# TensorE's waits of an attention slot moved in front of its scores

**Profiler page.** How to read it: one execution, slowest core, us unless ns; L and a number is a source line. 1 busy time by engine, 2 the same in 40 slices (tenths; PEclk the granted TensorE clock), 3 DMA queues, 4 the chain that set the end, 5 groups by cost and what they waited for, 6 DMA issues and landing times.

```text
span 1255.5 us, 20533 instructions; the slowest of 8 cores (1237.2 to 1255.5 us)
## 1 busy us (share of the span) xinstructions
PE 1051.0 (84%) x6352; PEld 485.3 (39%) x6352; DVE 698.1 (56%) x984; ACT 567.7 (45%) x1009; POOL 404.1 (32%) x431
## 2 busy tenths in 40 slices
PE   1898478877999787976889999897699989949995
PEld 1443233433444333433434444343344434424442
DVE  2436845786674355478856636557667463263304
ACT  3555253655664334545465543354555442243210
POOL 0233235232343345422333334553233343200003
PEclk9999778987999988989889999899699999979998
DMA  8823189444486847932347554263123224823431
GB/s 219 215 57 71 26 220 193 192 100 103 101 183 120 153 106 175 274 132 101 101 102 179 158 147 139 100 253 134 34 101 135 86 75 114 313 85 111 158 135 68
DMA packets 29866, 171.67 MB, mean 137 GB/s; under 512 B 4288, under 2 KB 4288, under 8 KB 16192
## 3 DMA queue, kind: packets, MB, share of 16 engines
q1 hardware_dynamic: 23184, 129.32, 29.2%
q0 software_dynamic: 6576, 41.03, 19.8%
HBM read 173.62 MB, written 37.75 MB: 168 GB/s over the span
## 4 chain that ended last, share of the span: by engine, by line
PE 61%; DVE 17%; DMA 8%; issue 8%; ACT 3%; POOL 1%; DVEq 1%; SPq 0%; POOLq 0%; ACTq 0%
PE pd L449 18%; PE pd L454 13%; PE pd L431 6%; PE pt L387 4%; DVE RR L659 4%; PE pd L420 4%; PE pd L444 4%; DMA WS<-w_down 3%; DMA WS<-w_gb 3%; PE po L400 3%; PE pd L439 3%; PE pz L376 3%; PE pd L423 2%; DMA ATB<-x 2%; DVE ST L583 1%
## 5 line engine op out<-in xcount | busy, mean ns | idle before, releaser
L659 DVE TENSOR_TENSOR_SCAN RR<-pz,RR,MSK 128x512 f32<-128x512 f32 x192 | 235.6, 1269 | 152.0 <-ACT pz L487 149.8
L760 POOL TENSOR_TENSOR AA<-RR 128x1024 bf16<-128x1024 f32 (+3 forms) x160 | 266.2, 1664 | 5.7 <-DVE RR L659 0.6
L454 PE MATMUL pd<-WS,ATB 128*128 128x512 bf16 x1024 | 235.5, 386 | 12.4 <-DMA WS<-w_down 10.6
L449 PE MATMUL pd<-H,WS 128*128 128x512 bf16 x1024 | 236.0, 388 | 2.6 <-ACT H L517 2.5
L487 ACT ACTIVATE pz<-pz 128x512 f32<-128x512 f32 (+3 forms) x320 | 151.6, 514 | 139.2 <-PE pz L376 139.2
L718 DVE TENSOR_TENSOR ATB<-pd,HB 128x512 bf16<-128x512 f32 x128 | 88.1, 689 | 121.5 <-ACT HB L547 121.4
L431 PE MATMUL pd<-HT,WS 128*128 128x512 bf16 x512 | 130.6, 408 | 26.3 <-DMA WS<-w_gb 11.8
L454 PEld LDWEIGHTS pd<-WS,ATB 128*128 128x128 bf16 x1024 | 97.3, 99 | 132.4 <-issue 22.7
L494 ACT ACTIVATE AS<-pt 128x1024 bf16<-128x1024 bf16 (+3 forms) x160 | 144.0, 900 | 6.4 <-PE pt L387 6.4
L449 PEld LDWEIGHTS pd<-H,WS 128*128 128x128 bf16 x1024 | 98.2, 99 | 122.6 <-issue 12.2
L547 ACT ACTIVATE HB<-pd 128x512 f32<-128x512 f32 x128 | 76.4, 597 | 134.9 <-PE pd L449 129.8
(11 more groups left out here) (85 smaller groups left out, 967.8 us busy)
## 6 DMA issues: line engine op xcount, KB each, us to landing
WS<-wbf SPq DMA_DIRECT2D x54, 1024.0 KB, 5.0
wbf<-WS SPq DMA_DIRECT2D x22, 1024.0 KB, 8.4
WS<-wbf SPq DMA_DIRECT2D x20, 768.0 KB, 6.1
WS<-w_up POOLq DMA_DIRECT2D x12, 1024.0 KB, 8.8
WS<-w_down POOLq DMA_DIRECT2D x12, 1024.0 KB, 11.3
WS<-w_gb POOLq DMA_DIRECT2D x12, 768.0 KB, 9.8
X<-x SPq DMA_DIRECT2D x16, 512.0 KB, 9.0
out<-X SPq DMA_DIRECT2D x16, 512.0 KB, 8.3
```

The lines of the kernel that those rows point to most:

```text
L449: i = e.matmul(bank(u), wblk(u, 8 * (a % 4) + k), H2[:, k, :], start=k == 0, stop=k == 7)
L454: i = e.matmul(bank(u), AT[:, 8 * (j % 4) + f, a * 128:(a + 1) * 128], wblk(u, 4 * f, 512), start=j % 4 == 0 and f == 0, stop=j % 4 == 3 a ...
L659: e.tensor_tensor_scan(out=r[:, hd, c0 + 1:513], data0=PZ[(2 * n + hd) % 3][:, c0:512], data1=MSK[:, 0:512 - c0], initial=1.0 if t["diag"] ...
L760: e.tensor_tensor(out=AA[n % 3][:, :, c0:512], in0=r[:, :, c0:512], in1=r[:, :, c0 + 1:513], op=ALU.subtract).then_inc(su_d, 1)
```

**Timings so far.**

| | before |
|---|---|
| median of three runs | 1258.33 us |
| the profiled execution: its own time / span | 1257.02 / 1255.5 us |
| spans of the 8 cores | 1237.2 to 1255.5 us |
| granted TensorE clock of the slowest core, mean | 0.926 |
| PE (TensorE matmul) busy | 1051.0 us, 84% |
| DVE (VectorE) busy | 698.1 us, 56% |
| ACT (ScalarE) busy | 567.7 us, 45% |
| POOL (GpSimd) busy | 404.1 us, 32% |
| chain that ended last | PE 61%, DVE 17%, DMA 8%, issue 8%, ACT 3% |

**Computes.**

```python
h = rmsnorm(x, g_pre_mix)                                   # x: (8, 2048, 1024)
u_pool, q, k, v = split(h @ w_in)                           # 8 heads of 64
y_pool = multiscale_pool(u_pool, w_pool_mix, pool_scale) @ w_br_pool
# stick-breaking attention, strictly causal, blocks of 128 queries
z = q @ k.T * 64 ** -0.5
log_1mb = where(mask, log_sigmoid(-z), 0)
tail = reverse_cumsum(log_1mb) - log_1mb
attn = where(mask, exp(log_sigmoid(z) + tail), 0)
y_sb = (attn @ v) @ w_br_sb
g = sigmoid(h @ w_gate + b_gate)
x = x + rmsnorm((g[:D] * y_pool + g[D:] * y_sb) @ w_out, g_post_mix)
h2 = rmsnorm(x, g_pre_mlp)
x = x + rmsnorm(relu(h2 @ w_up) ** 2 @ w_down, g_post_mlp)
```

**Modification.** TensorE's part of a slot is rewritten. All its waits now stand ahead of the scores: the scores' own (`da`, `sc_d`), the transposes' (`ev_d`, `su_d`) and those of the value products (`ot_d` and `da`, in the slots whose value step opens a head pair or a panel). The value products' wait for `ev_d` at k + 1 (k = n - 3) is gone; the one ahead of the scores asks for m = n - 2, the same number. The matmuls, their order and their signals are unchanged, as are the other engines.

```diff
             def attend(n):
+                m, k = n - 2, n - 3
                 if n < NST:
-                    t = STEPS[n]
-                    p, hp, q, c, c0 = t["p"], t["hp"], t["q"], t["c"], t["c0"]
+                    p = STEPS[n]["p"]
                     if n == 0 or STEPS[n - 1]["p"] != p:
                         e.wait_ge(da, ACTS[("K", p, 3, 0)])
                     if n:
                         e.wait_ge(sc_d, 2 * n - 1)
+                if m > 0:
+                    e.wait_ge(ev_d, min(m, NST))
+                if 0 <= m < NST:
+                    e.wait_ge(su_d, m + 1)
+                if 0 <= k < NST and STEPS[k]["first"]:
+                    if STEPS[k]["grp"]:
+                        e.wait_ge(ot_d, STEPS[k]["grp"])
+                    if STEPS[k]["hp"] == 0:
+                        e.wait_ge(da, ACTS[("V", STEPS[k]["p"], 3, 0)])
+                if n < NST:
+                    t = STEPS[n]
+                    hp, q, c, c0 = t["hp"], t["q"], t["c"], t["c0"]
                     for hd in range(2):
...
                     i.then_inc(qk_d, 1)
-                m = n - 2
                 if 0 <= m < NST:
-                    t = STEPS[m]
-                    e.wait_ge(su_d, m + 1)
-                    if m:
-                        e.wait_ge(ev_d, m)
                     for hd in range(2):
...
                     i.then_inc(tr_d, 1)
-                m = n - 3
-                if 0 <= m < NST:
-                    t = STEPS[m]
+                if 0 <= k < NST:
+                    t = STEPS[k]
                     hp, q, c, b0 = t["hp"], t["q"], t["c"], t["c0"] // 128
-                    e.wait_ge(ev_d, m + 1)
-                    if t["first"] and t["grp"]:
-                        e.wait_ge(ot_d, t["grp"])
-                    if t["first"] and t["hp"] == 0:
-                        e.wait_ge(da, ACTS[("V", t["p"], 3, 0)])
                     for b in range(b0, 4):
```

More of the change, by code:

```diff
@@ L378, in attend @@
                     i.then_inc(qk_d, 1)
-                m = n - 2
                 if 0 <= m < NST:
-                    t = STEPS[m]
-                    e.wait_ge(su_d, m + 1)
-                    if m:
-                        e.wait_ge(ev_d, m)
                     for hd in range(2):
-                        for b in range(t["c0"] // 128, 4):
+                        for b in range(STEPS[m]["c0"] // 128, 4):
                             i = e.transpose(PT3[:, hd, b * 128:b * 128 + 128], AA[m % 3][:, hd, b * 128:b * 128 + 128], IDN[:])
                     i.then_inc(tr_d, 1)
-                m = n - 3
-                if 0 <= m < NST:
-                    t = STEPS[m]
+                if 0 <= k < NST:
+                    t = STEPS[k]
                     hp, q, c, b0 = t["hp"], t["q"], t["c"], t["c0"] // 128
-                    e.wait_ge(ev_d, m + 1)
-                    if t["first"] and t["grp"]:
-                        e.wait_ge(ot_d, t["grp"])
-                    if t["first"] and t["hp"] == 0:
-                        e.wait_ge(da, ACTS[("V", t["p"], 3, 0)])
                     for b in range(b0, 4):
@@ L401, in attend @@
                                          VV[:, 4 * c + b, (2 * hp + hd) * 64:(2 * hp + hd) * 64 + 64],
-                                         AS[m % 2][:, hd, b * 128:b * 128 + 128], start=t["first"] and b == b0,
+                                         AS[k % 2][:, hd, b * 128:b * 128 + 128], start=t["first"] and b == b0,
                                          stop=c == 0 and b == 3, skip_group_check=True)
```

**Forecast.** The prediction reckoned in TensorE's (PE's) waits and seams in the slots; the part given states no bound outright. 1258.3 us, plus 7 for the moved waits, minus 3 for the seams, gave about 1262 us; range 1249 to 1271 us.

**Effect.** The edit cost 0.86% of the run time.

The changed kernel took 1268.78 us (median of four runs, 1267.79 to 1269.52) beside 1259.24 us of the kernel before on the same chip. The ratio is 1.0086 with a 95% interval of 1.0064 to 1.0107: slower by 0.86%, which on 1259 us is 10.8 us (8.1 to 13.5). The profiled execution took 1269.52 us, its span is 1268.0 us, and the mean granted clock of its cores is 0.929, against 0.931 before. This time and those of the experiments are medians of the executions in which no die ran at a lower clock than the other; a loss in us is the ratio less 1, times the time of the kernel before.

The account below looks back on a forecast made before the run.

Parts of the forecast that it names:

- Which waits would cost: Slots opening a head pair, plus the subtraction's wait: moved in front, scores and transposes no longer run under them; 8, 2, 1 us.
- nine openings of a head pair: Slots where value products waited for ScalarE's copy, 8.6 us in all; each adds up to 0.87 us, 8 us.
- six more: Further head-pair openings with less than 0.87 us to spare before the copy's wait; 0.4 us each, 2 us.
- The 1 us for the subtraction: GpSimd's subtraction, waited for 0.9 us in two slots; with scores behind it too, perhaps 1 us more.
- 11 us of idle counted as 7 us of time: PE's idle added by the moved waits, entered in the sum as only +7 us of kernel time.
- A gain of 0.02 us a slot, 3 us in all, from taking waits out of the seams between TensorE's groups: Seams between scores, transposes and value products: regrouped waits credited with 0.02 us in each of 160 slots, 3 us.
- The dropped wait frees nothing: Value products' wait for ScalarE's copies: same count as the transposes' wait before it, so dropping it gains 0 us.
- The way to the other side: Met waits stop PE's queue: two seams a slot lose 0.05 us each, 16 us against 7; 1249 us; faster by over 0.2%: 0.28.
- the forecast of +4 us: Whole kernel: 7 us added by moved waits, 3 us gained at the seams; 1258.3 us becomes about 1262 us.

**Why the prediction was right in direction and too small in size.**

The main cause of the 10.8 us is the wait for ScalarE's copy of a head pair's finished output, moved from the value products to the head of the slot. ScalarE first works 0.69 us on the tile of the dense unit that TensorE has just finished and then 0.59 us on the copy, so the copy comes late in the slot. Before, TensorE did the scores and transposes (0.87 us) meanwhile; with the wait in front it idles, in the example 1.47 us instead of 0.60 us. With this one wait moved and nothing else the kernel was slower by 8.8 us (6.0 to 11.6); with the full change but this wait put back, by 1.9 us (-0.9 to 4.7).

- **Which waits would cost: right, its parts not all.** The prediction counted up to 0.87 us in each of nine openings of a head pair (8 us), 0.4 us in each of six more (2 us), and 1 us where scores now stand behind GpSimd's subtraction: 11 us of idle. The nine openings gained 0.61 to 0.88 us each, 7.4 us on the slowest core (less 0.52 us that one of them had waited for a scan before). Of the other six only two waited for the copy on every core, 1.86 us instead of the 0.96 us that they had waited for a scan, and a third for 0.68 us on four of the 8 cores; that this comes to 2 us again is luck. The 1 us for the subtraction didn't come: in the one slot left with that wait it was 0.45 us, against two waits of 0.9 us before. The wait for the copy grew from 8.6 to 20.5 us, and all waits of the slots together by 10.0 us (means of 8 cores).
- **11 us of idle counted as 7 us of time: failed, and the larger miss.** The step from 11 to 7 was a discount, for TensorE's 61% share of the chain that ended last and for clock that it was to win back by resting. No run shows it. The idle gained was 10.0 us and the time lost 10.8 us (8.1 to 13.5), so the idle time passed into the end in full: a share of the chain over the whole span says nothing of the places where these openings lie. The mean granted clock didn't rise (0.929 against 0.931), and in the kernel before idle time didn't go with more clock: from 690 to 750 us, with TensorE busy throughout, it was granted 1.00 (2.4 GHz), and from 870 to 900 us, with TensorE busy for 13.1 us, 0.66 in the mean, between its levels of 1.2 and 2.4 GHz. With the copy's wait moved alone, 7.9 us of idle came with 8.8 us (6.0 to 11.6); that interval alone would still allow a smaller discount.
- **A gain of 0.02 us a slot, 3 us in all, from taking waits out of the seams between TensorE's groups: failed.** The seams are the same to 0.01 us with no wait in them (medians): 0.32 us behind long scores, 0.16 us behind short ones, and 0.10 us between the weight loads of transposes and products. The prediction had itself argued that most of a seam isn't the waits' doing; that was right, and should have made this term zero.
- **The dropped wait frees nothing: right.** It asked for the number that the wait before it had asked for, and with both it and the other waits gone from the seams, those did not shrink.
- **The way to the other side, a faster kernel because each met wait had stopped TensorE's queue for 0.05 us: ruled out.** With 638 more met waits the kernel took 4.0 us (0.9 to 7.1) more, 6 ns each, most of it behind scores of less than 512 columns, too short to cover them. So the three waits a slot that stood there before had next to nothing to give back.
- **Not foreseen: what waits cost behind the one that ends last.** In slots where TensorE stands for VectorE's scan, the two waits that now come after the scan's are worked off only once it has ended: 0.22 us each time (1.42 against 1.64 us from scan to scores). With the scan's wait put last it was 1.42 us again. Where the scan ends just before TensorE comes to the slot, the scores start up to 0.25 us late for the same reason: 1.8 us in some 11 slots of the changed kernel, of which the 10.0 us above hold only 0.6 us. The slots' waits rose by 3.1 us with the copy's wait back and the scan's first, and by 1.0 us with the scan's last. The Trainium skill, "Perfetto Trace Analysis", section "Identifying Dependency Chains", says that an instruction which waits on several engines may get separate EventSemaphore instructions ahead of it; by that rule the list of waits is a list of instructions. The trace agrees: the scan's and the eviction's waits of the kernel before stand in it as 159 such records each, 51 ns long, and three waits in a row behind a late scan as three records 0.1 us apart.

In sum, the forecast of +4 us was made of +7 and -3, and what was measured is nearly 9 for the copy's wait, some 2 for the rest (not resolved by the times alone) and nothing gained that can be seen. That the sum pointed the right way is the merit of the openings; the discount took it from 11 to 7 us and the gain that didn't come to 4. What stays open is the size of the rest: the rows show 0.2 us in some ten slots that wait for a scan, 2 us of late scores in some twelve others, and 0.15 to 0.5 us in two where the scores now stand for the subtraction, more than 4 us together, of which some may be won back elsewhere; the timed comparison says only that it is under 5 us.

**What to carry to other kernels.**

Put a wait as late as its data allows, just ahead of the first instruction that needs it: gathered at the head of a group it turns work that ran under the wait into idle time, and the price is the length of that work times the number of places where the wait really stands. Waits that are long met cost almost nothing here while TensorE had matmuls of 512 columns to work on, so there is little to gain by removing or grouping them. Where several waits must stand together, the one that ends last goes last.

**What the runs showed of the hardware that was not expected.**

- A met wait has a record of 51 ns but costs 6 ns in the mean (638 more waits, 4.0 us, interval 0.9 to 7.1). It is covered by 512 columns of matmul ahead of it, and shows behind 128 columns: 0.16 us became 0.225 us in the median of 16 slots.
- With TensorE standing, two waits behind the one that was waited for cost 0.22 us, 0.11 us each, ten times as much or more; their records start 0.1 us apart.
- The seams of about 0.1 us between scores, transposes and products are not the waits' doing: they are there without any. Whether they belong to the change of the matmuls' operand shape or to something else in this sequence was not tried.
